# Moving four gate sums of the first layer from behind the last attention head into the steps of the last three heads

## The edit

The first four sums of the second gate leave their place behind the last step of layer 0's attention: sum 0 goes to the end of step 13, sum 1 to the end of step 14, sums 2 and 3 to the end of step 15. VectorE signals `cols_summed` (TensorE adds those columns in step 17) after the steps, so behind the four sums instead of ahead of them. No instruction is added or removed.

```diff
+GATE2_WITHIN = {13: (0,), 14: (1,), 15: (2, 3)}
 NEXT_SUMS = {0: 5, 1: 1, 2: 1, 3: 1, 4: 1, 5: 1, 6: 1, 7: 1}
...
             if step == O_READY_AT:
                 norm_heads()
+            for j in GATE2_WITHIN.get(step, ()):
+                sum_gate2(0, j)
             sum_next(summed, NEXT_SUMS.get(step, 0))
             summed += NEXT_SUMS.get(step, 0)
         dve.sem_inc(s["cols_summed"], 1)
-        for j in range(4):
-            sum_gate2(0, j)
         add_out(0, 0, 0)
         for j in range(4, 6):
             sum_gate2(0, j)
```

## The computation

```python
c_act = silu(c)
for l in range(2):
    mod = c_act @ mod_w[l] + mod_b[l]                  # [1, 6 * 1024]
    shift1, scale1, gate1, shift2, scale2, gate2 = split(mod, 6)
    h = rms_norm(x, norm1_g[l]) * (1.0 + scale1) + shift1
    mix = diff_fox_mixer(h, ...) if l % 2 == 0 else stick_breaking_mixer(h, ...)
    x = x + gate1 * mix
    h = rms_norm(x, norm2_g[l]) * (1.0 + scale2) + shift2
    x = x + gate2 * hier_moe(h, ...)                   # 32 experts, weights 2 MB a matrix
```

## Baseline

| | before |
|---|---|
| median of 3 runs | 1233.07 us (1231.32 to 1233.27) |
| the profiled execution | 1236.04 us, span 1234.3 us |
| PE busy (TensorE) | 904.9 us, 73% |
| DVE busy (VectorE) | 324.9 us, 26% |
| ACT busy (ScalarE) | 171.6 us, 14% |
| DMA, mean over the span | 397 GB/s, 490.09 MB |
| chain that ended last | DMA 49%, PE 43%, SPq 3%, DVE 2% |

### Its profile

How to read it: one execution, slowest core, us unless ns; L and a number is a source line. 1 busy time by engine, 2 the same in 40 slices (tenths; PEclk the granted TensorE clock), 3 DMA queues, 4 the chain that set the end, 5 groups by cost and what they waited for, 6 DMA issues and landing times.

```text
span 1234.3 us, 13382 instructions
## 1 busy us (share of the span) xinstructions
PE 904.9 (73%) x5499; PEld 414.9 (34%) x5499; DVE 324.9 (26%) x644; ACT 171.6 (14%) x398; POOL 14.9 (1%) x81
## 2 busy tenths in 40 slices
PE   7999999656556566564879999965657575565667
PEld 4444445212222222131447664622222221222233
DVE  1478784101010101010136778501101010101011
ACT  2223413000000000000030454300000000000000
POOL 4000000000000000000000000000000000000000
PEclk8999999878787777878999999988777787877889
DMA  9998799999999999999999947899999999999998
GB/s 357 361 398 282 282 389 410 419 426 428 427 428 428 428 430 427 429 425 427 421 397 404 385 172 309 349 403 427 428 428 427 428 428 427 430 426 429 427 425 308
DMA packets 75671, 490.09 MB, mean 397 GB/s; under 512 B 18125, under 2 KB 18261, under 8 KB 48737
## 3 DMA queue, kind: packets, MB, share of 16 engines
q1 hardware_dynamic: 75312, 488.25, 96.1%
q10 hardware_dynamic: 304, 1.07, 0.2%
HBM read 488.25 MB, written 1.05 MB: 396 GB/s over the span
## 4 chain that ended last, share of the span: by engine, by line
DMA 49%; PE 43%; SPq 3%; DVE 2%; issue 1%; ACT 1%; DVEq 0%; ACTq 0%
DMA tokens<-in_moe_w_dram 46%; PE bank L1185 13%; PE bank L849 8%; PE bank L1256 5%; PE bank L904 4%; PE bank L1061 4%; DMA ring<-in_moe_w_dram 2%; SPq L523 2%; PE bank L1167 1%; PE bank L757 1%; DMA ring<-in_mod_w_dram 1%; PE bank L972 1%; SPq L528 1%; PE bank L988 1%; PE bank L1017 1%
## 5 line engine op out<-in xcount | busy, mean ns | idle before, releaser
L1185 PE MATMUL bank<-ring,region 128*32 128x512 f32 x1456 | 272.9, 690 | 156.9 <-DMA tokens<-in_moe_w_dram 83.7
L1256 PE MATMUL bank<-ring,region 128*32 128x512 f32 x704 | 128.6, 736 | 125.0 <-DMA ring<-in_moe_w_dram 72.1
L1185 PEld LDWEIGHTS bank<-ring,region 128*32 128x32 f32 x1456 | 68.3, 123 | 328.3 <-issue 282.2
L1185 PE MATMUL bank<-work,region 128*32 128x512 f32 x256 | 138.8, 700 | 0.0
L1185 PE MATMUL bank<-tokens,region 128*32 128x512 f32 x256 | 138.8, 700 | 0.0
L2352 DVE TENSOR_TENSOR region<-region,bank 128x512 f32<-128x512 f32 x16 | 11.0, 688 | 444.1 <-PE bank L1185 444.1
L849 PE MATMUL bank<-ring,tokens 128*128 128x512 f32 x256 | 114.3, 596 | 0.0
L1256 PEld LDWEIGHTS bank<-ring,region 128*32 128x32 f32 x704 | 34.1, 132 | 208.7 <-issue 190.7
L1476 ACT ACTIVATE region<-bank,shift,scale 128x128 f32<-128x128 f32 x64 | 24.0, 456 | 468.9 <-PE bank L1167 468.9
L2365 DVE TENSOR_TENSOR region<-bank,region 128x512 f32<-128x512 f32 (+1 forms) x34 | 22.4, 660 | 251.5 <-PE bank L1256 235.8
L1167 PEld LDWEIGHTS bank<-region,h 128*128 128x128 f32 x512 | 66.9, 209 | 37.5 <-issue 37.5
(11 more groups left out here) (308 smaller groups left out, 921.0 us busy)
## 6 DMA issues: line engine op xcount, KB each, us to landing
ring<-in_moe_w_dram SPq DMA_DIRECT2D x130, 2048.0 KB, 19.2
work<-in_moe_w_dram SPq DMA_DIRECT2D x22, 2048.0 KB, 23.6
tokens<-in_moe_w_dram SPq DMA_DIRECT2D x22, 2048.0 KB, 28.1
ring<-in_mod_w_dram SPq DMA_DIRECT2D x20, 2048.0 KB, 14.7
ring<-in_moe_w_dram SPq DMA_DIRECT2D x8, 1536.0 KB, 13.3
ring<-in_moe_w_dram SPq DMA_DIRECT2D x10, 1024.0 KB, 14.9
ring<-in_od_w_in_dram SPq DMA_DIRECT2D x5, 2048.0 KB, 20.8
ring<-in_mod_w_dram SPq DMA_DIRECT2D x8, 1024.0 KB, 14.4
```

Source lines behind the costliest of these rows:

```text
L1185: last = pe.matmul(bank[which][32 * j:32 * j + 32, :], m.seated[:, k, 32 * j:32 * j + 32], weights(4 * which + j, k * FE), start=(k == 0), ...
L1256: last = pe.matmul(bank[half][32 * j:32 * j + 32, :], m.hidT[:, c, 32 * j:32 * j + 32], weights(8 + j, c * D + half * COL), start=(c == 0) ...
```

## Expected

The prediction took the stream of expert weights, released by TensorE's projection, to set the rest of the kernel: 0.78 us later, the 0.9 us DMA lead lost, so 1233.07 us plus 0.7 us gave 1233.8 us, range 1231.3 to 1236.0.

## Measured

Run time stayed within half a per cent, up by 0.19%.

| | before | after |
|---|---|---|
| median | 1234.03 us (1231.32 to 1236.35, 22 runs) | 1236.32 us (1233.2 to 1239.6, 22 runs) |
| ratio to the kernel before | 1 | 1.0019 (95% interval 1.0012 to 1.0027) |
| the profiled execution | 1236.04 us, span 1234.3 us | 1237.87 us, span 1236.1 us |

The kernel became 2.3 us slower.

A forecast was written before the change was run, and what follows sets the result against it.

The forecast's parts named there:

- what the sums do on the path: VectorE, steps 13 to 15: sum 0 delays the output projection by 0.78 us; the fourth sum ends about 0.9 us earlier.
- the earlier slot: Expert tile's slot, freed by the fourth gate sum at 165.9 us: DMA resumes 0.9 us earlier, then loses that as idle time.
- the whole gap of 2.5 us: DMA stands still from about 164.5 us, an expert tile waiting for its slot; closing it all would give 1230.6 us.
- the load behind the last projection: Sixth expert tile's load, waiting 15.2 us until 192.2 us for TensorE's last projection; its release comes 0.78 us later.
- the price of the delay: Stream of expert weights behind the projection: goes on 0.7 to 0.8 us later, giving +0.7 us, 0.06%.
- the base: Whole kernel before the change: 1233.07 us, to which the prediction added 0.7 us.
- the stream's term: Expert weight stream after TensorE's later release: 0.7 to 0.8 us later than before.
- a wrong sign: TensorE's start not delayed, earlier slot carries through: 1232.2 us, or 1230.6 us with the gap closed; chance of faster 0.07.

The follow-up runs named there:

- 0.8 us earlier with the projection on time: Against the kernel before: sum 0 at the end of step 14, sums 1 to 3 at the end of step 15; 1234.46 us, ratio 1.0008.

## Afterwards

### Why the prediction was wrong in its time, and right in how the change acts

**The main cause.** The sum put ahead of the row minimum of step 14 starts TensorE's output projection 0.79 us later (4.85 instead of 4.06 us after the norm of the heads), the weight loads behind it that wait for TensorE's releases are issued 0.78 us or more later, and when the stream of expert weights is steady again, at 244 us, it is 0.52 MB behind, 1.2 us at 432 GB/s. With that one sum moved alone the stream is behind by the same 0.52 MB (0.48 MB if counted from its norm of the heads) and the kernel took 1235.2 us beside 1234.19 us, 1.0011 times the kernel before (1.0001 to 1.0022). With all four sums there, the projection starts 4.75 us later, the stream is 6.8 us behind and the kernel took 1240.5 us, 1.0058 (1.004 to 1.0076). So the later start costs time, and by the stream's lag it accounts for an estimated 1.2 of the 2.3 us measured for the change; the rest has no shown cause, see below.

**Right: what the sums do on the path.** The forecast was 0.78 us of delay for the projection and a fourth sum that ends 0.9 us earlier. The trace shows 0.79 us and 1.0 us, and the 0.93 us that VectorE idled ahead of the last division filled.

**Right: the earlier slot is worth nothing.** The forecast said that the DMA stream would give its lead back, as later loads wait for TensorE. With three of the sums left out, the slot came free 4 us earlier, the whole gap of 2.5 us closed, and by 244 us the stream was level with that of the kernel before (37.22 against 37.29 MB), at 1.0007 (0.9995 to 1.0018) of its time. The place was not the one forecast, though. The prediction saw the lead consumed at the load behind the last projection, near 194 us, where it took the stream to run nearly dry; the first profile of the kernel before has 352 GB/s from 194 to 196 us, a short dip, and from 190 to 204 us the change lost only 0.08 MB against the second one. With the change it went for the larger part between 168 and 176 us (395 against 426 GB/s), at a load that waits for a TensorE step behind the first half of the projection, and the loss came between 204 and 214 us (343 against 381 GB/s).

**Wrong: the price of the delay.** The step was that a delay of 0.78 us moves the weight stream by 0.7 to 0.8 us. By the bytes it moved it by 1.2 us at 244 us in one pair of profiles (the second of before and the first of the change, where the norm of the heads starts at 152.53 and 152.52 us) and by 1.0 us in the other (the first of before and the second of the change, 154.76 and 154.77 us). The loads were late by the 0.78 us forecast; the prediction took a late load to cost its lateness and no more, and that term is 0.2 to 0.5 us too small. Why it costs more is not shown. It is not only that the earlier slot lets the stream run ahead and then short of queued loads: with one sum moved alone the slot came free when it did before, and the stream lost as much. What the earlier slot does by itself is mixed: 0.8 us earlier with the projection on time, the stream was 0.19 MB (0.4 us) behind, and 4 us earlier, with three sums left out, 0.07 MB (0.2 us). The steady part then runs at 429 to 432 GB/s (224 to 244 us, all kernels but the most delayed one), and both pairs still show 0.42 to 0.44 MB at 550 us. The Trainium skill's page "DMA: Bandwidth & Descriptors", section "Where 436 GB/s comes from", puts the ceiling of the ports into SBUF at 435 GB/s and has transfers from HBM bound lower, at about 358 GB/s. The steady stream agrees with the first, at 432 GB/s, and not with the second; the measurement decides.

**Wrong: the base and the range.** The median of three runs before was 1233.07 us, that of 22 runs 1234.03 us. Of the 2.5 us by which 1236.32 us lies above the forecast of 1233.8 us, about 1.0 us is this base, 0.5 us the stream's term, and 1.1 us the part without a shown cause, for which the prediction had no term. The range, up to 1236.0 us, allowed for a wrong sign and not for a base that moves by itself: these 22 runs of the kernel before lie between 1231.3 and 1236.4 us.

**Open: the other 1.1 us, and how the lag reaches the end.** The change as a whole is hardly chance: it was 1.0019 (1.0012 to 1.0027) and, run again, 1.0022 (1.0011 to 1.0033), while the kernel before against itself was 0.9992 (0.9983 to 1.0001). The 1.1 us beyond the stream's lag are not so clear, as the interval of the change overlaps that of the kernel with one sum moved alone (1.0001 to 1.0022). A rival cause stays open here, the earlier slot: with it and the projection on time the kernel was at 1.0008 (0.9995 to 1.002), which together with 1.0011 makes the 1.0019 of the change; but that interval takes in 1, and the lags of the streams do not add up in this way (0.52 and 0.19 MB apart, 0.52 MB together).

Nor do the profiles carry the lag to the end. Between 550 and 570 us, the second profile of before and then the first of the change (window, length, busy us by engine, granted clock, DMA share, GB/s):

```profile
550.00:560.00 10.00, 10.00 (x77) 6.11 (x80) 1.37 (x4) 1.51 (x4) 0.00 (x0) 0.82 1.02 433
560.00:570.00 10.00, 6.28 (x52) 1.88 (x48) 0.00 (x0) 0.60 (x1) 0.00 (x0) 0.86 0.89 357
```

```profile
550.00:560.00 10.00, 9.68 (x77) 3.44 (x76) 0.69 (x3) 1.69 (x5) 0.00 (x0) 0.91 1.00 424
560.00:570.00 10.00, 3.42 (x17) 0.93 (x21) 0.00 (x0) 0.42 (x1) 0.00 (x0) 0.60 1.01 429
```

The stream fell to 357 GB/s in the first and not in the second, and at 600 us the change was 0.08 MB ahead of the kernel before. In the other pair it is the other way round (428 GB/s before, 342 GB/s after, behind a granted clock of 0.96 and 0.61 from 550 to 560 us), and the change was 1.14 MB behind. So a difference between executions, larger than the lag, lies on top of it, and only the times of many runs tell what is left at the end.

In the profiles such amounts go with TensorE's clock, from one execution to the next. At half clock between 20 and 30 us one profile of the kernel before and one of the change reached the heads 2.2 us later than the others. In the tail of layer 0's experts, one profile of the change had four products at 3.78 us that took 1.98 us in the other, and the kernel with three sums left out, whose projection starts on time, showed the 3.78 us too (0.68 granted from 630 to 640 us). After a wait of 5.51 us ahead of the projection, with all four sums in step 13, its first eight products took 5.22 instead of 3.7 us. The Trainium skill's page "TensorE: Matmul & The Clock Gate", section "What's actually happening", says: "the default state is throttled, and activity releases the throttle." This last row agrees: 0.79 granted behind the long wait, 1.00 from 168 us on. The change lengthens the wait ahead of the projection (2.53 us after, 1.74 and 0.77 us in the two profiles before), but in both of its profiles the projection ran at full clock. Over its runs the mean granted clock was 0.8666 (22 runs) and 0.8654 (11 runs), against 0.8678 for the kernel before, and its slower runs mostly had the lower clocks (0.862 at 1238.88 us, 0.872 at 1233.2 us). That goes with a clock that falls more often, somewhere; it does not show that the change makes it fall, and no run isolated it.

### What to carry to other kernels

Work that fills an engine's idle time must not stand ahead of what another engine waits for: find the next instruction whose result leaves the engine, and put the filler behind it. Before counting on a buffer that comes free earlier, look at the loads queued behind it; if they wait for an engine that doesn't get faster, the lead is given back within a few loads. For a change worth a microsecond, take the base from many runs, count times from a common event ahead of the change, and compare the bytes moved by a later time: 0.52 and 0.45 MB were plain in two pairs of profiles where the times of single runs spread over 5 us. Such a lag holds for that time only; what is left of it at the end has to come from many runs.

### What the runs showed of the hardware that was not expected

Executions of one and the same program differ by 2.2 us ahead of 155 us, because TensorE was granted 0.74 instead of 1.00 of its clock between 20 and 30 us, and by about 2 us in one tail, where the same products took 3.78 or 1.98 us behind equal waits of 1.66 us. A weight stream that runs at 432 GB/s with loads queued fell to 332 to 343 GB/s from 204 to 214 us, around four loads of 512 KB that wait for TensorE, in the three kernels that had freed the slot 0.8 to 4 us earlier; of the two that had not, it ran at 359 GB/s with the later projection and at 381 GB/s without (profiles whose norms lie within 0.43 us). Near 560 us the same stream fell to 342 to 357 GB/s for 10 us in five of the eight profiles, with 0.61 to 0.82 of the clock granted in the 10 us ahead, and ran on at 428 to 429 GB/s in one of before and one of the change, with 0.96 and 0.91; no run shows that the one causes the other.
